# Reordering weight splits, one statistics product and one gain in a differential and stick-breaking attention stage

## The diff under test

- The gain of the memory's keys is no longer the scale of the ScalarE copy behind the transposes (a value for each partition) but a VectorE multiplication by a row, ahead of the norm's factor (`norm_heads` with `gain`), in both layers; the gain's values move from `COLS` to `ROWS`.
- The `splits.until` calls of ScalarE and VectorE in the mixer are placed and counted differently.
- On TensorE the first transposes come after five steps of projection group 2, not four; the memory's statistics product comes at score step 0 into banks 6 and 7, not at step 3 into bank 5; all four output banks are opened at once; the first two stick-breaking scores may use banks 6 and 7.
- ScalarE's copies of the stick-breaking queries and keys come one score step later; the differential output's copies and low halves come behind the loop; VectorE, not ScalarE, copies the stick-breaking output out of PSUM.

```diff
--- before.py
+++ after.py
@@ -84,12 +84,12 @@
 
 COLS = (("norm_mix", 16), ("norm_ffn", 16), ("b_ada", 96), ("c", 8), ("ffn_norm_2", 32),
         ("mix_norm_2", 16), ("xm_norm_2", 16), ("xm_mem_norm_2", 16), ("mla_q_norm_2", 4),
-        ("mla_kv_norm_2", 2), ("xm_q_norm_2", 2),
-        ("xm_k_norm_2", 2))
+        ("mla_kv_norm_2", 2), ("xm_q_norm_2", 2))
 ROWS = (("nsa_q_gain", 128), ("nsa_k_gain", 128), ("moba_q_gain", 128), ("moba_k_gain", 128),
         ("diff_q_norm_2", 64), ("diff_k_norm_2", 64), ("diff_lambda_q1_2", 64),
         ("diff_lambda_k1_2", 64), ("diff_lambda_q2_2", 64), ("diff_lambda_k2_2", 64),
-        ("diff_subln_2", 128), ("mla_qk_norm_q_2", 96), ("mla_qk_norm_k_2", 96))
+        ("diff_subln_2", 128), ("mla_qk_norm_q_2", 96), ("mla_qk_norm_k_2", 96),
+        ("xm_k_norm_2", 256))
 
 
 def offsets(table):
@@ -1098,14 +1098,14 @@
                 def abin_out(i):
                     squared = []
                     if i < 2:
-                        splits.until(("abin", i, 1), 2 - i)
+                        splits.until(("abin", i, 1), 2)
                     act.wait_ge(*at(("column done", st)))
                     for t in range(TT):
                         squared += evacuate((("abin", i), t),
                                             [(0, 512, tok_ab[:, t, 512 * i:512 * i + 512])],
                                             [(0, 8, HD, "head")] if i < 2 else [],
                                             rcol[:, 0, t:t + 1])
-                    splits.until(("abin", i, 1), 1 if i == 5 else 2)
+                    splits.until(("abin", i, 1), 2)
                     rsqrts(squared)
 
                 abin_out(0)
@@ -1114,9 +1114,9 @@
                 for c in range(DC):
                     run(mem_sq[:, c, :], mem[:, c, :], ACT.Square, "act_squares",
                         ("squares", "mem", c))
+                splits.until(("abin", 2, 0), 2)
                 for j in range(2):
                     copies(("tr ab", 0, j), ab_t[:, 0, 2 * j:2 * j + 2, :])
-                splits.until(("abin", 2, 0), 2)
                 for j in range(2):
                     copies(("tr ab", 1, j), ab_t[:, 1, 2 * j:2 * j + 2, :])
                 abin_out(2)
@@ -1140,6 +1140,10 @@
                         copies(("tr ab", a, j), ab_t[:, a, 2 * j:2 * j + 2, :], scale)
 
                 for i in range(len(heads) + LAG + 1):
+                    if i == 9:
+                        late_copies(2, HD ** -0.5)
+                    if i == 10:
+                        late_copies(3)
                     if LAG <= i < len(heads) + LAG:
                         turned_copy(heads[i - LAG], base + i - LAG)
                     if i < len(heads):
@@ -1147,12 +1151,7 @@
                     if i == 1:
                         act.wait_ge(*at("lambda dots"))
                         run(lam[:, 0:2], lam[:, 0:2], ACT.Exp, "act_step", "lambda exps")
-                    if i == 3:
                         column_rstd("mem", 1, D)
-                    if i == 8:
-                        late_copies(2, HD ** -0.5)
-                    if i == 9:
-                        late_copies(3)
                     if i < len(heads):
                         mem_hi(0, i)
                     for _ in range(beside_diff(i)):
@@ -1171,8 +1170,6 @@
                         run(e, e, ACT.Exp, "act_step", scale=-1.0)
                         act.wait_ge(*own("act"))
                         run(e, e, ACT.Ln, "act_softplus", ("softplus", i), bias=1.0)
-                    if i == 0:
-                        splits.until((("xkv", 0), 0, 1))
                     if 2 <= i < 10:
                         n = i - 2
                         act.wait_ge(*at(("log weight", n)))
@@ -1184,15 +1181,10 @@
                             rsqrt(wt[:, t, 16:20], wt[:, t, 20:24], P, "act_rs", ("subln rs", t))
                     for _ in range(2):
                         next(more, None)
-                    if i == 8:
-                        for j in range(2):
-                            y_copies(("tr y", "diff", j), 2 * j, y_ab)
                 for _ in more:
                     pass
-                act.wait_ge(*at(("stick pv", 7)))
-                for t in range(TT):
-                    run(y[:, 1, t, :], psum[:, 4 + t, :], ACT.Copy, "act_step",
-                        ("free", ("out", "stick", 4 + t)), *([("y", "stick")] if t else []))
+                for j in range(2):
+                    y_copies(("tr y", "diff", j), 2 * j, y_ab)
                 mixer_out(0, "diff", y_ab)
 
             def mixer_out(l, name, to):
@@ -1347,8 +1339,7 @@
                     run(q_sq[:, 2 * j:2 * j + 2, :], b, ACT.Square, "act_squares",
                         ("squares", ("q", l), j), ("free", job))
                 for j in range(2):
-                    copies(("tr x", l, j), x_t[l][:, 1, 2 * j:2 * j + 2, :],
-                           col("xm_k_norm_2", l))
+                    copies(("tr x", l, j), x_t[l][:, 1, 2 * j:2 * j + 2, :])
                 k = n_sq[0]
                 n_sq[0] += 1
                 rsqrts([(k, 8, P)])
@@ -1483,9 +1474,9 @@
                           skip_group_check=True)
                 stats(st, squares, DC, 4, b)
 
-            def column_stats(key, chunks, pool=SIDE):
-
-                b = open_bank(("stats", key), pool)
+            def column_stats(key, chunks):
+
+                b = open_bank(("stats", key), SIDE)
                 for t in range(TT):
                     for n, (a, ready) in enumerate(chunks):
                         if t == 0:
@@ -1956,7 +1947,7 @@
                                     for i in range(2) for t in range(TT)], ready, pool)
 
                 steps = abin(2)
-                advance(steps, 4)
+                advance(steps, 5)
                 turn_in(0, SIDE)
                 whole_of(steps)
                 turn_in(1, SIDE)
@@ -1969,7 +1960,7 @@
                 scores, turn, weighted = head_steps(
                     loop_heads(("diff", 0)),
                     {0: [("copied", ("tr ab", 0, 1)), ("copied", ("tr ab", 1, 1))]},
-                    {0: ([("tok", (("abin", 2), 1))], (4, 6)), 4: ([], (5, 7))})
+                    {0: ([("tok", (("abin", 2), 1))], (4, 5, 6, 7))})
                 for i in range(8 + LAG + 1):
                     if i < 8:
                         scores(i)
@@ -1978,8 +1969,8 @@
                     if i > LAG:
                         weighted(i - LAG - 1)
                     advance(more, beside_diff(i))
-                    if i == 3:
-                        column_stats("mem", [(mem_sq[:, 0, :], ("squares sum", "mem"))], (5,))
+                    if i == 0:
+                        column_stats("mem", [(mem_sq[:, 0, :], ("squares sum", "mem"))])
                     if i == 8:
                         turn_in(2, ATT)
                     if i == 9:
@@ -1992,7 +1983,7 @@
                 zq, zk = ab_t[:, 2], ab_t[:, 3]
                 for i in range(11):
                     if i < 8:
-                        b = open_bank(("z", i), ATT if i < 2 else stick)
+                        b = open_bank(("z", i), stick)
                         r = slice(HD * (i % 2), HD * (i % 2) + HD)
                         pe.matmul(b[:, 0:S], zk[r, i // 2, 0:P], zq[r, i // 2, :], start=True,
                                   stop=True)
@@ -2371,7 +2362,7 @@
                         refine_heads(k, n, width)
                         ts(factor, rs[:, k % 4, 0:n], -width ** -0.5, None, ALU.mult, None)
                         return
-                elif gain is not None:
+                else:
                     tt(raw, raw, gain.unsqueeze(1).broadcast_to([rows_, n, width]), ALU.mult)
                 refine_heads(k, n, width, rows_)
                 r = over(rs[0:rows_, k % 4, 0:n], n, width)
@@ -2861,7 +2852,8 @@
 
             def xk_head(l, t, kk):
                 raw = kv_x[l][:, t, 0:512].rearrange("p (h d) -> p h d", d=P)
-                norm_heads(kk, ((("xkv", l), 0), t), raw, 4, P, ("cross head", l, 1, t))
+                norm_heads(kk, ((("xkv", l), 0), t), raw, 4, P, ("cross head", l, 1, t),
+                           gain=row("xm_k_norm_2", P, l))
 
             def kv_beside(l):
 
@@ -2870,7 +2862,7 @@
                     for n in range(2):
                         for k in range(4):
                             if k == 3:
-                                splits.until((("xkv", l), g, n), 1 if l == 0 and g and n else 2)
+                                splits.until((("xkv", l), g, n), 2)
                                 if n and not g:
                                     ks += [head_sums(4, P, of=xk_sq[l]) for t in range(TT)]
                             if g == 1 and n == 0 and k in (0, 2):
@@ -2897,19 +2889,16 @@
                 dve.tensor_copy(qk_gain[:], psum[0:MQ, tally.bank("qk gain"), 0:1]).then_inc(
                     *sig("dve_freed", ("free", "qk gain")))
                 for i in range(2):
-                    if i == 0:
```

(29 more changed lines are left out.)

## What the kernel has to compute

```python
def diff_stickbreak_mixer(h, w_in, w_out, q_norm, k_norm, lq1, lk1, lq2, lk2, subln, lambda_init):
    proj = h @ w_in
    qa, ka, va, qb, kb, vb = jnp.split(proj, AB_SPLITS, axis=-1)      # 6 x 512 columns
    qa = rope(rms_norm_2(to_heads(qa, 8), q_norm))
    ka = rope(rms_norm_2(to_heads(ka, 8), k_norm))
    lam = exp(sum(lq1 * lk1)) - exp(sum(lq2 * lk2)) + lambda_init
    oa = differential_attention(qa, ka, to_heads(va, 4), lam, 64 ** -0.5)
    oa = rms_norm_2(oa, subln) * (1.0 - lambda_init)
    ob = stick_breaking_attention(to_heads(qb, 8), to_heads(kb, 8), to_heads(vb, 8), 64 ** -0.5)
    return concatenate([from_heads(oa), from_heads(ob)], -1) @ w_out

def memory_cross_attention(h, m, w_q, w_kv, q_norm, k_norm, w_o):
    q = rms_norm_2(to_heads(h @ w_q, 4), q_norm)
    k, v = jnp.split(m @ w_kv, 2, axis=-1)
    k = rms_norm_2(to_heads(k, 4), k_norm)
    ...
```

## Baseline

| | before |
|---|---|
| median of 3 runs | 2152.02 us (2151.36 to 2152.11) |
| profiled execution's own time | 2152.02 us |
| its span in the trace | 2150.2 us |
| granted TensorE clock, mean | 0.973 |
| PE busy | 2046.8 us (95%) |
| DVE busy | 1454.5 us (68%) |
| ACT busy | 1092.4 us (51%) |

### Its profile

How to read it: one execution, slowest core, us unless ns; L and a number is a source line. 1 busy time by engine, 2 the same in 40 slices (tenths; PEclk the granted TensorE clock), 3 DMA queues, 4 the chain that set the end, 5 groups by cost and what they waited for, 6 DMA issues and landing times. The chain is left out here.

```text
span 2150.2 us, 32146 instructions
## 1 busy us (share of the span) xinstructions
PE 2046.8 (95%) x12942; PEld 1813.9 (84%) x12942; DVE 1454.5 (68%) x2301; ACT 1092.4 (51%) x1724; POOL 26.0 (1%) x46
## 2 busy tenths in 40 slices
PE   7999889999999899999999998899999999999999
PEld 4779888888789888898888778788898898888888
DVE  6677578877676586657766575467667757755774
ACT  3545445534555455545545555455445546745552
POOL 1001000000001000000000000000000000000000
PEclk9989999999899999999999999999999999889999
DMA  9445448876344366555555324255555553333554
GB/s 323 162 144 204 162 142 271 273 249 222 138 157 161 117 196 219 182 186 190 182 181 191 137 79 137 99 170 183 186 183 181 194 179 111 109 118 99 190 177 143
DMA packets 266212, 372.29 MB, mean 173 GB/s; under 512 B 8400, under 2 KB 160336, under 8 KB 266064
## 3 DMA queue, kind: packets, MB, share of 16 engines
q1 hardware_dynamic: 264736, 368.97, 51.3%
q10 hardware_dynamic: 1328, 1.26, 0.2%
HBM read 369.15 MB, written 1.05 MB: 172 GB/s over the span
## 5 line engine op out<-in xcount | busy, mean ns | idle before, releaser
L2199 DVE TENSOR_TENSOR parts<-ring,parts 128x2048 fp32r<-128x2048 f32 (+2 forms) x304 | 675.7, 2223 | 436.5 <-ACT parts L703 435.6
L703 ACT ACTIVATE parts<-ring 128x2048 fp32r<-128x2048 f32 (+2 forms) x304 | 565.4, 1860 | 616.3 <-PE psum L1454 321.6
L1454 PE MATMUL psum<-h,parts 128*128 128x512 f32 x1920 | 675.6, 397 | 0.0
L1452 PE MATMUL psum<-h,parts 128*128 128x256 f32 x1920 | 539.6, 281 | 2.4 <-DVE parts L2199 2.4
L1454 PEld LDWEIGHTS psum<-h,parts 128*128 128x128 f32 x1920 | 360.4, 188 | 86.3
L1452 PEld LDWEIGHTS psum<-h,parts 128*128 128x128 f32 x1920 | 362.8, 189 | 2.8 <-DVE parts L2199 2.8
L1446 PE MATMUL psum<-h,parts 128*128 128x256 f32 (+1 forms) x2088 | 269.7, 289 | 15.2 <-DVE h L2199 8.1
L1446 PEld LDWEIGHTS psum<-h,parts 128*128 128x128 f32 (+1 forms) x2088 | 259.1, 194 | 18.2 <-issue 16.6
L1446 PE MATMUL psum<-parts,h 128*128 128x512 f32 (+1 forms) x864 | 220.0, 410 | 7.7 <-DVE parts L2199 6.6
L1446 PEld LDWEIGHTS psum<-parts,h 128*128 128x128 f32 x864 | 167.2, 204 | 44.3 <-issue 5.6
L1454 PE MATMUL psum<-hid_hl,parts 128*128 128x512 f32 x528 | 188.2, 400 | 0.0
(11 more groups left out here) (255 smaller groups left out, 2156.0 us busy)
## 6 DMA issues: line engine op xcount, KB each, us to landing
ring<-in_w_ada SPq DMA_DIRECT2D x48, 1024.0 KB, 5.3
ring<-in_w_ffn_in SPq DMA_DIRECT2D x88, 512.0 KB, 4.9
ring<-in_ffn_w_gate SPq DMA_DIRECT2D x88, 512.0 KB, 3.7
ring<-in_ffn_w_up SPq DMA_DIRECT2D x88, 512.0 KB, 4.7
ring<-in_w_in SPq DMA_DIRECT2D x36, 1024.0 KB, 4.9
ring<-in_ffn_w_down SPq DMA_DIRECT2D x32, 1024.0 KB, 5.1
ring<-in_w_ffn_out SPq DMA_DIRECT2D x16, 1024.0 KB, 5.2
ring<-in_ffn_w_down SPq DMA_DIRECT2D x16, 768.0 KB, 4.4
```

The costliest lines, as they stand in the source:

```text
L703: act.activation(out, in_, func, **kw).then_inc(*sig(name, *keys))
L1452: pe.matmul(bank[:, 0:S], wt_hl[1], act[:, 0, :], start=start, stop=False, skip_group_check=True)
L1454: return pe.matmul(bank.rearrange("p (a s) -> p a s", a=2), wt_hl[0], act, start=False, stop=stop, skip_group_check=True)
L2199: dve.tensor_tensor(out, a, b, op).then_inc(*sig(name, *keys))
```

## Forecast, written ahead of the run

TensorE, in order and hardly idle from 1192 to 1244 us, was taken as the bound, so delays there are not won back. 2.5 + 3 + 1.3 + 1.4 + 0.5 - 1.7 = 7 us lost, hence 2159 us, range 2153.5 to 2165.

## Measured

Slower: a run takes 0.83% more time than it did.

| | before | after |
|---|---|---|
| median | 2151.69 us (4 runs, 2150.99 to 2152.11) | 2169.94 us (4 runs, 2165.58 to 2171.53) |
| ratio | | 1.0083, 95% interval 1.0067 to 1.0098 |
| the profiled execution's own time | 2152.02 us | 2175.77 us |
| its span | 2150.2 us | 2174.0 us |
| granted TensorE clock, mean | 0.973 | 0.968 |

The change costs about 18 us.

What follows compares the result with a forecast made beforehand.

Steps and rivals of the forecast that it cites:

- Early splits: VectorE splits ahead of the second key head and first scores' masking: 2.5 us at the head, 3 us at the statistics product.
- the delayed key head: Transposes opening the scores wait for the second key head, behind a 2.28 us VectorE split: some 2.5 us later.
- the statistics product: Memory's product, moved from fourth to first score step, waits for the chain behind the transposes: 3 us more TensorE idle time.
- The late copies: Copies that free score banks stand behind a ScalarE split that waits for a panel's release: about 1.3 us lost.
- The gain of the keys: Two new 128x512 multiplications in the stick-breaking loop, where VectorE is busy back to back: 0.69 us each, 1.4 us lost.
- the second layer's pair: The second layer's two gain multiplications: may add 0.5 us.
- The gain at the end: Last split ahead of the output projection (TensorE idled 3.77 us) made earlier, VectorE takes the final copy: 1.7 us won net.

## Afterwards

### Why the prediction was wrong: the direction held, the loss was two and a half times as large

The prediction was 2159 us, a loss of 7 us; the measured loss is 18 us (ratio 1.0083). **The measured loss has two main causes: VectorE splits moved ahead of the second key head and the first scores, with the early statistics product and the early opening of the output banks (the stretch that holds them grew by 9 to 10 us, and lost 8 to 9 with them undone), and one more VectorE split moved ahead of the evacuation of the attention's output banks (7.5 to 8 us). Part of both, some 4 us of the first and 2 us of the second, is TensorE's work at a lower clock behind the wait, not the wait itself.** With both undone and the rest of the change kept, the kernel took 2153.19 us beside 2153.13 us before (ratio 0.9992 to 1.0029); with only the second undone it took 2164.55 us, and the changed kernel beside it 2170.88 us. The rest of the change may still cost up to 6 us: the interval allows it, and with both undone the trace has 185.4 us from the mixer's statistics product to the cross attention's, where the one trace of the kernel before has 179.2 and the changed kernel 199.3 and 200.2.

**Early splits: the waits came where forecast.** The prediction put 2.5 us on the delayed key head, about one split's own 2.28 us, and 3 us on the statistics product. The trace shows 3.6 us (4.43 against 0.84) and 1.2 us of added wait: 4.8 us against 5.5. The key head's wait is larger because VectorE also stood 1.51 us for ScalarE's half before it could make the split; the statistics product's is smaller (2.1 us in a second trace of the changed kernel, which makes 5.7 in all). That the sum came close is in part luck. The two were not undone separately, nor apart from the banks' opening.

**A missing term: TensorE's clock behind a wait.** The waits explain 4.8 us of the 9.1 us that this part grew by. The rest is the same TensorE work taking longer. The windows view gives it (from:to in us, length, busy time and instructions of PE, PEld, DVE, ACT and POOL, the granted clock, DMA share, GB/s), here for the kernel after ahead of the wait, behind it, and later:

```profile
1183.59:1187.90 4.31, 4.31 (x21) 3.28 (x19) 2.70 (x7) 4.02 (x8) 0.00 (x0) 1.00 0.40 152
1192.39:1197.20 4.81, 3.45 (x12) 2.47 (x12) 0.00 (x0) 3.43 (x5) 0.00 (x0) 0.50 0.21 82
1197.24:1202.70 5.46, 5.43 (x13) 3.80 (x12) 4.43 (x7) 2.07 (x6) 0.00 (x0) 0.52 0.21 51
1204.36:1211.00 6.64, 6.64 (x23) 4.95 (x22) 1.25 (x5) 2.83 (x9) 0.00 (x0) 0.74 0.04 13
1211.20:1222.00 10.80, 10.80 (x54) 8.18 (x54) 7.67 (x18) 7.14 (x16) 0.00 (x0) 1.00 0.32 99
```

TensorE worked at full clock up to 1187.9, stood still for 4.43 us, and was granted 0.50, the lower of its two levels (1.2 of 2.4 GHz), when it began again; it had the full clock again in the last window. Eight transposes took 1.94 instead of 1.07 us, four score matmuls 1.62 instead of 1.13, the next twelve projection matmuls 5.43 instead of 4.34 and the eighteen behind the second scores 5.98 instead of 4.38: 0.87 + 0.49 + 1.09 + 1.60 = 4.05 us. Waits and clock together are 8.9 of the 9.1 us. The scores and the eighteen, from TensorE's timelines of the kernel after and then of the kernel before, both 1148 to 1390 us:

```profile
1195.69 1.62 PE L1630 MATMUL psum<-feat 64*128 64x128 f32 x4 [1.36 <-ACT tok L703]
...
1205.21 5.98 PE L1437 MATMUL psum<-parts,h 128*128 128x512 f32 x18
```

```profile
1191.17 1.13 PE L1639 MATMUL psum<-feat 64*128 64x128 f32 x4 [1.41 <-ACT tok L703]
...
1197.35 4.38 PE L1446 MATMUL psum<-parts,h 128*128 128x512 f32 x18
```

Of the clock the Trainium skill says, in "TensorE: Matmul & The Clock Gate", Part 1, "the default state is throttled, and activity releases the throttle"; the trace agrees, with 0.50 behind the wait and 1.00 further on. A second trace of the changed kernel has about 4 us of slower work there too, but on other instructions: behind the same wait the twelve projection matmuls took 4.48 us and the eighteen 6.36.

**The step that failed most: the split ahead of the evacuation.** The prediction read the bank change and the panel counts apart, priced each moved split at its own 2.28 us and not at what it would wait for, and gave the first stick-breaking score no wait: a term of 7.5 us was put at nothing. In the kernel before, the banks' evacuation ran at 1242.29, as soon as the attention's sums were there, and a score that needed bank 6 would not have been late. But the change also put one further split in front of the evacuation on VectorE, and this split waits for a ScalarE half that is made only when TensorE has ended the last projection group. VectorE stood 9.03 us, and TensorE 7.54 us at the score, again with a lower clock behind it (0.60 over the next 5.9 us):

```profile
1252.10:1255.00 2.90, 2.90 (x14) 2.11 (x13) 0.00 (x0) 0.73 (x2) 0.00 (x0) 1.00 0.32 125
1262.60:1268.50 5.90, 5.90 (x16) 4.38 (x16) 2.96 (x6) 1.54 (x3) 0.00 (x0) 0.60 0.33 127
1268.60:1280.00 11.40, 11.40 (x58) 9.07 (x57) 8.10 (x15) 6.91 (x14) 0.00 (x0) 1.00 0.00 0
```

The work behind it took some 2.2 us more than the same work before (1.19, 0.63 and 4.48 us against 0.70, 0.38 and 3.00); against that, the waits for VectorE later in the loop shrank from 1.9 to 0.8 us. That the split's place is the cause, and the bank for the most part only where it is met, three runs show. With the first two scores on their old banks again and the split left, TensorE waited 5.3 us at the next point instead, and 2 of the 10 us of this stretch came back. With VectorE's split moved behind the evacuation, but only after step 2 of the stick-breaking loop, the wait became 6.53 us at the panel's own product. Only with the split in step 1 of that loop (counted from 0), behind the evacuation and ahead of the panel's use, did both waits go, and 7.5 us of the stretch with them. Conversely the kernel before with only that further split (on ScalarE and VectorE) and the new banks lost 8 us (ratio 1.0013 to 1.0058) with the same 7.5 us wait. Of VectorE the Trainium skill says in "PSUM — Partial Sum Buffer", section "Engine vs sequencer instructions", that its queue is a strict FIFO; the trace agrees, as the evacuation, ready at 1252.3, began at 1260.01, right behind the split.

**The late copies were sized right.** For the copies that free score banks, now behind a ScalarE split, 1.3 us was forecast; the transpose of the scores waited 1.67 us instead of 0.25.

**The gain of the keys cost nothing that can be seen.** Its two multiplications on VectorE are there (0.68 us each, at 1299.27 and 1307.08), but the waits of TensorE for VectorE around them stayed: 2.62 us against 2.66, none against 0.23, 1.73 against 1.68. The 1.4 us forecast for them did not come out; no run undid them alone. For the second layer's pair 0.5 us was forecast; no wait of TensorE behind the first cross attention's start grew by more than 0.1 us in the trace.

**The gain at the end was there in waits, and the stretch is no shorter.** For the last split made ahead and VectorE's final copy a gain of 1.7 us was forecast. From the seventh stick-breaking score to the cross attention the waits at the loop's end and at the output projection fell from 10.8 us (2.66, 0.23, 1.68, 1.19, 1.22, 3.77) to 7.6 us (2.62, 1.73, 0.50, 1.68, 1.07). But the stretch went from 57.9 to 59.0 us: the granted clock from 1314 to 1321 us was 0.57 in the kernel after, where it was 1.00 in the same work of before, and the first 48 matmuls of the output projection took 7.60 us against 5.89. Whether the new order causes the lower clock stays open. In all seven traces with the new end these matmuls took 7.4 to 8.5 us and the stretch 58.4 to 59.7; but the kernel before with the further split and the new banks, which has the old end, took 7.23 us for them and 60.0 for the stretch.

### What to carry to other kernels

Where an engine works in order and its work is placed by hand, ask for each moved item two things: what it waits for itself, and what stands behind it; an item that waits for the end of a stage must not stand in front of the work that frees buffers for the next stage, and it has a latest place too. When a change makes TensorE wait for some us at full clock, look up in a trace what the work behind a wait of that length took, and add it: here 4 us on 4.8 us of added waits, and 2 us on a wait of 7.5. Read a wait's cause by moving the suspected item, not the place where the wait shows: giving the scores their old banks back moved most of the wait to the next product.

### What the runs showed of the hardware that was not expected

Behind a wait of 4.43 us the granted clock stayed at or near half for some 10 us in which TensorE's work had small waits in it (0.50 and 0.52, then 0.74 on average), and behind one of 7.54 us it was 0.60 over the next 5.9 us of unbroken work: in this trace the longer wait cost less in clock.

The moment at which TensorE reaches the mixer's statistics product lay between 1148.6 and 1162.2 us in the traces, although the work ahead of it is nearly the same in all kernels. The time of a run goes with its mean granted clock: of the 21 runs of the kernel before on one chip the fastest had 0.980 (2136.54 us) and the slowest 0.969 (2160.14 us). Single runs of this kernel on the chips of the experiments can therefore not show an effect of 5 us, while the stretch from the transposes of the stick-breaking queries to the seventh stick-breaking score was 50.94 and 50.86 us in the two traces of the kernel after, and 43.37 and 43.36 us in those of the two kernels with the split back in its place. The stretch ahead of it repeats less well: 89.4 to 92.4 us in the five traces that keep the early splits and the early statistics product, 81.8 and 83.1 with them undone, 80.3 and 78.8 in the kernel before and in the one with only the later split and banks changed.
